# Two products of the next stage issued in the last turn of the stage before it

**Trace summary.** One profiled execution on the slowest core, in us unless ns is written; L12 is line 12 of the kernel. 1 busy time (PEld: TensorE's weight loads), 2 busy tenths in 40 slices (PEclk: granted clock), 3 DMA queues, 4 the chain that ended last, 5 costly groups with the idle time before them and its releaser, 6 DMA issues. The chain is left out here.

```text
span 1687.5 us, 25810 instructions
## 1 busy us (share of the span) xinstructions
PE 1552.6 (92%) x9770; PEld 1299.3 (77%) x9786; DVE 993.6 (59%) x1458; ACT 702.6 (42%) x1235; POOL 334.4 (20%) x247
## 2 busy tenths in 40 slices
PE   8999799997899999999899999889989689999990
PEld 8999688886777777777688888678868668888870
DVE  4433357775466666663343444443335689999995
ACT  3222233333345454443422232223452257777762
POOL 0333104441244443343100000000001010000005
PEclk8999899998999999999999999889999699999995
DMA  8322212220211111111333333516300989999944
GB/s 254 83 75 77 57 51 75 69 65 15 64 51 51 51 51 52 51 51 50 102 96 91 99 90 97 187 67 183 99 2 1 349 307 400 398 398 400 398 186 162
DMA packets 219730, 228.08 MB, mean 135 GB/s; under 512 B 9600, under 2 KB 165376, under 8 KB 219520
## 3 DMA queue, kind: packets, MB, share of 16 engines
q1 hardware_dynamic: 216336, 214.89, 38.9%
q0 software_dynamic: 3312, 12.06, 1.9%
HBM read 210.68 MB, written 16.25 MB: 134 GB/s over the span
## 5 line engine op out<-in xcount | busy, mean ns | idle before, releaser
L258 PE MATMUL bank<-xres_lo,ring_lo 128*128 128x512 f32 x1088 | 409.9, 413 | 5.0 <-DVE ring_lo L246 5.0
L258 PEld LDWEIGHTS bank<-xres_lo,ring_lo 128*128 128x128 f32 x1088 | 206.0, 189 | 49.5 <-DVE ring_lo L246 5.4
L258 PE MATMUL bank<-xT_lo,ring_lo 128*128 128x512 f32 x448 | 176.2, 393 | 0.0
L258 PE MATMUL bank<-m_yhi,ring_lo 128*128 128x512 f32 x384 | 123.9, 397 | 6.1 <-DVE yT_lo L1612 6.1
L241 ACT ACTIVATE ring_lo<-ring 128x1024 fp32r<-128x1024 f32 x80 | 84.3, 1057 | 89.6 <-PE bank L258 86.3
L246 POOL TENSOR_TENSOR ring_lo<-ring,ring_lo 128x1024 fp32r<-128x1024 f32 x36 | 85.9, 2386 | 152.1 <-ACT ring_lo L241 152.1
L273 PE MATMUL bank<-ring_lo,xres_lo 128*128 128x256 f32 x384 | 108.8, 283 | 0.0
L246 DVE TENSOR_TENSOR ring_lo<-ring,ring_lo 128x1024 fp32r<-128x1024 f32 x44 | 54.2, 1235 | 75.1 <-ACT ring_lo L241 74.6
L258 PE MATMUL bank<-yT_lo,ring_lo 128*128 128x512 f32 (+1 forms) x256 | 94.5, 369 | 0.0
L258 PEld LDWEIGHTS bank<-xT_lo,ring_lo 128*128 128x128 f32 x448 | 85.2, 190 | 11.7
L258 PEld LDWEIGHTS bank<-m_yhi,ring_lo 128*128 128x128 f32 x384 | 73.4, 191 | 22.9 <-issue 6.3
(11 more groups left out here) (475 smaller groups left out, 3946.2 us busy)
## 6 DMA issues: line engine op xcount, KB each, us to landing
ring<-in_mix_w_in SPq DMA_DIRECT2D x104, 512.0 KB, 3.9
yT<-in_moe_w_gate SPq DMA_DIRECT2D x8, 2048.0 KB, 12.8
yT<-in_moe_w_up SPq DMA_DIRECT2D x8, 2048.0 KB, 14.2
w<-in_moe_w_gate SPq DMA_DIRECT2D x8, 2048.0 KB, 14.8
yT<-in_moe_w_down SPq DMA_DIRECT2D x8, 2048.0 KB, 13.1
w<-in_moe_w_up SPq DMA_DIRECT2D x8, 2048.0 KB, 14.6
w<-in_moe_w_down SPq DMA_DIRECT2D x8, 2048.0 KB, 12.7
expert_rows<-e_ye SPq DMA_DIRECT2D x16, 512.0 KB, 10.1
```

Of the source, the lines that this page charges most:

```text
L258: ins = nc.tensor.matmul(psum[j % 2][:, 0:cols], a, b[:, k, :], start=(k + m == 0), stop=(k == KT - 1 and m == 2))
```

**Starting point.**

| what | value |
|---|---|
| time, median of 3 runs (range) | 1691.19 us (1688.66 to 1692.84) |
| the profiled execution | 1689.58 us, span 1687.5 us |
| TensorE busy | 1552.6 us (92% of the span) |
| VectorE, ScalarE, GpSimd busy | 993.6, 702.6, 334.4 us |
| mean granted TensorE clock | 0.956 of full speed |
| window 196 to 204 us: TensorE busy, clock | 1.97 us, 0.63 |
| window 204 to 208 us: TensorE busy, clock | 0.17 us, 0.50 |
| window 212 to 224 us: TensorE busy, clock | 12.00 us, 1.00 |
| window 412 to 416 us: TensorE busy, clock | 0.00 us, 0.63 |
| window 416 to 420 us: TensorE busy, clock | 0.88 us, 0.50 |
| window 424 to 428 us: TensorE busy, clock | 1.87 us, 0.50 |

**Computes.**

```python
def hybrid_mixer(x, w_in, ...):
    (gdn_qkv, gdn_z, gdn_a, gdn_b, ssd_xbc, ssd_z, ssd_dt,
     ret_q, ret_k, ret_v, ret_g, gate_logits) = split_columns(x @ w_in)
    y_gdn = gated_deltanet_branch(...)   # 8 heads: causal convolution of 4 taps, silu, gated delta rule, RMS norm
    y_ssd = ssd_branch(...)              # 4 groups: convolution, silu, decay attention, gate, RMS norm
    y_ret = retention_branch(...)        # 4 heads: rotary, decay attention, layer norm, gate
    merged = gates[0] * (y_gdn @ w_proj_gdn) + gates[1] * (y_ssd @ w_proj_ssd) + gates[2] * (y_ret @ w_proj_ret)
    return merged @ w_out

def ssd_branch(xbc, z, ...):
    xbc = silu(causal_depthwise_conv(xbc, conv_w, conv_b))
    ...
    y = y * silu(z)
    y = y.reshape(bsz, seq, SSD_GROUPS, SSD_INNER // SSD_GROUPS)
    y = y * rsqrt(mean(square(y), -1) + RMS_EPS)
    return y.reshape(...) * norm_w
```

**Patch.** The first two products of the state space stage are issued in the last turn of retention: one before the transposes of the normalized output and one after them. The first two of the delta-net are issued in the last turn of the state space stage, both before the transposes except the last of the second's 8 slices, which comes after them. Their splits move with them, and so do those of the third (for the state space stage of the fourth too): for the state space stage GpSimd makes the rests of products 0 and 1, VectorE those of 2 and 3 after its last gating; for the delta-net VectorE makes the rests of 0 and 1 ahead of the addition to `y` and that of 2 after the normalization. The next stage begins with products 2 and 3, which go to banks of their own, and the convolutions of products 0 and 1 can begin there at once. The buffer of the rounded weights (`hi4`) is allocated around both stages.

Product, buffers:

```diff
-            def features3(self, pe, j, i, hi, rhs_hi, rhs_lo, cols=S, rhs_split=None, k0=0, k1=KT):
+            def features3(self, pe, j, i, hi, rhs_hi, rhs_lo, cols=S, rhs_split=None, k0=0, k1=KT, bank=None):
 
 
                 if k0 == 0:
                     pe.wait_ge(lo_ready[j % 2], self.split_count(j, i))
-                    pe.wait_ge(g_free[j % 2], self.count(j, i))
+                    if bank is None:
+                        pe.wait_ge(g_free[j % 2], self.count(j, i))
+                bank = psum[j % 2] if bank is None else bank
                 for k in range(k0, k1):
                     if rhs_split:
                         rhs_split(k)
                     for m, (a, b) in enumerate(((hi[j % len(hi)][:, k, :], rhs_hi), (hi[j % len(hi)][:, k, :], rhs_lo), (ringlo[:, j, k, :], rhs_hi))):
-                        ins = nc.tensor.matmul(psum[j % 2][:, 0:cols], a, b[:, k, :], start=(k + m == 0), stop=(k == KT - 1 and m == 2))
+                        ins = nc.tensor.matmul(bank[:, 0:cols], a, b[:, k, :], start=(k + m == 0), stop=(k == KT - 1 and m == 2))
                 if k1 == KT:
                     ins.then_inc(g_ready[j % 2], 1)
...
+        gdn_hi = [ringlo[:, 4], ringlo[:, 5], ringlo[:, 4], ringlo[:, 5]]
...
+        both = ExitStack()
+        hi4 = both.enter_context(nc.sbuf_tensor("rs_hi", [P, 4, KT, P], f32r))
+        ssd_hi = [hi4[:, b] for b in (2, 3, 0, 1, 0, 1)]
...
-            hi6 = b2("hi", [P, 6, KT, P], f32r)
-            hi = [hi6[:, j] for j in range(6)]
+            hi2 = b2("hi", [P, 2, KT, P], f32r)
+            hi = [hi4[:, j] for j in range(4)] + [hi2[:, j] for j in range(2)]
```

In the retention stage, in the order TensorE, ScalarE, GpSimd, VectorE:

```diff
+                        else:
+                            ssd_g.features3(pe, 0, 0, ssd_hi, xsplit, xlo)
                         pe.wait_ge(q_["on_ready"], i + 1)
                         for a in range(2):
                             for n in range(NT):
                                 ins = nc.tensor.transpose(psum[3 + a][:, n * P:(n + 1) * P], on[:, n, a, :], ident)
                             ins.then_inc(q_["oT_psum"], 1)
+                        if not more:
+                            ssd_g.features3(pe, 1, 0, ssd_hi, xsplit, xlo)
...
-                        if more:
-                            for j in range(2):
+                        for j in range(2):
+                            if more:
                                 g.split_hi(act, j, i + 1, hi)
+                            else:
+                                ssd_g.split_hi(act, j, 0, ssd_hi)
...
                             for j in range(2, 6):
                                 g.split_hi(act, j, i + 1, hi)
+                        else:
+                            for j in range(2, 4):
+                                ssd_g.split_hi(act, j, 0, ssd_hi)
...
+                        else:
+                            for j in range(2):
+                                ssd_g.split_lo(pool, nc.gpsimd, j, 0, ssd_hi)
...
+                        if not more:
+                            for j in range(2, 4):
+                                ssd_g.split_lo(dve, nc.vector, j, 0, ssd_hi)
```

In the state space stage, in the order TensorE, ScalarE, VectorE:

```diff
-            hi4 = b2("hi", [P, 4, KT, P], f32r)
-            hi = [hi4[:, b] for b in (2, 3, 0, 1, 0, 1)]
+            hi = ssd_hi
+
+            def bank_of(j, i):
+
+                return psum[8 - j] if j >= 2 and isinstance(i, int) and i == 0 else psum[j % 2]
...
+                        else:
+                            gdn_g.features3(pe, 0, 0, gdn_hi, xsplit, xlo)
+                            gdn_g.features3(pe, 1, 0, gdn_hi, xsplit, xlo, k1=KT - 1)
                         pe.wait_ge(q_["on_ready"], i + 1)
                         for a in range(2):
                             for n in range(NT):
                                 ins = nc.tensor.transpose(psum[2 + a][:, n * P:(n + 1) * P], vk[:, n, a * P:(a + 1) * P], ident)
                             ins.then_inc(q_["oT_psum"], 1)
+                        if not more:
+                            gdn_g.features3(pe, 1, 0, gdn_hi, xsplit, xlo, k0=KT - 1)
                         if more:
                             for j in range(3, 4):
                                 g.features3(pe, j, i + 1, hi, xsplit, xlo)
                         pe.wait_ge(q_["y_done"], i * 2 + 2)
 
-                    for j in range(4):
-                        g.features3(pe, j, 0, hi, xsplit, xlo)
+                    for j in range(2, 4):
+                        g.features3(pe, j, 0, hi, xsplit, xlo, bank=bank_of(j, 0))
...
+                        else:
+                            gdn_g.split_hi(act, 0, 0, gdn_hi)
+                            gdn_g.split_hi(act, 1, 0, gdn_hi)
...
+                        else:
+                            gdn_g.wait_ready(act, 0, 0)
+                            gdn_g.split_hi(act, 2, 0, gdn_hi)
...
-                    for j in range(4):
-                        g.split_hi(act, j, 0, hi)
...
+                        if not more:
+                            for j in range(2):
+                                gdn_g.split_lo(dve, nc.vector, j, 0, gdn_hi)
...
+                        else:
+                            gdn_g.split_lo(dve, nc.vector, 2, 0, gdn_hi)
...
-                    for j in range(4):
-                        g.split_lo(dve, nc.vector, j, 0, hi)
```

In the delta-net stage, in the order TensorE, ScalarE, VectorE:

```diff
-            hi = [ringlo[:, 4], ringlo[:, 5], ringlo[:, 4], ringlo[:, 5]]
+            hi = gdn_hi
+
+            def bank_of(j, i):
+
+                return psum[j] if j >= 2 and isinstance(i, int) and i == 0 else psum[j % 2]
...
-                    for j in range(4):
-                        g.features3(pe, j, 0, hi, xhi, xlo)
+                    for j in range(2, 4):
+                        g.features3(pe, j, 0, hi, xhi, xlo, bank=bank_of(j, 0))
...
-                        g.split_hi(act, j, 0, hi)
                     for j in range(3):
                         tap(j, 0, True)
-                        if j < 2:
-                            g.split_hi(act, j + 2, 0, hi)
-                        else:
+                        if j == 0:
+                            g.split_hi(act, 3, 0, hi)
+                        elif j == 2:
                             g.split_hi(act, 0, 1, hi)
                         tanh(j, 0)
...
-                    for j in range(2):
-                        g.split_lo(dve, nc.vector, j, 0, hi)
                     for j in range(3):
-                        taps(j, 0, (lambda: g.split_lo(dve, nc.vector, j + 2, 0, hi)) if j < 2 else None)
+                        taps(j, 0, None if j else (lambda: g.split_lo(dve, nc.vector, 3, 0, hi)))
                         silu(j, 0, 0)
```

More of the change, by code:

```diff
@@ L378, in body @@
                         for half in range(2):
-                            g.pair_tokens3(pe, 2, half, i, hi6[:, 2:4], xsplit, xlo)
+                            g.pair_tokens3(pe, 2, half, i, hi4[:, 2:4], xsplit, xlo)
                         pe.wait_ge(q_["y_done"], i * 2 + 2)
@@ L413, in body @@
                             for half in range(2):
-                                g.pair_tokens3(pe, 0, half, i + 1, hi6[:, 0:2], xsplit, xlo)
+                                g.pair_tokens3(pe, 0, half, i + 1, hi4[:, 0:2], xsplit, xlo)
+                        else:
+                            ssd_g.features3(pe, 0, 0, ssd_hi, xsplit, xlo)
                         pe.wait_ge(q_["on_ready"], i + 1)
@@ L437, in _ @@
                     ins.then_inc(s_sm, 1)
-                    g.pair_tokens3(pe, 0, 0, 0, hi6[:, 0:2], xsplit, xlo)
+                    g.pair_tokens3(pe, 0, 0, 0, hi4[:, 0:2], xsplit, xlo)
                     pe.wait_ge(s_cum, 1)
@@ L443, in _ @@
                     ins.then_inc(s_sm, 1)
-                    g.pair_tokens3(pe, 0, 1, 0, hi6[:, 0:2], xsplit, xlo)
+                    g.pair_tokens3(pe, 0, 1, 0, hi4[:, 0:2], xsplit, xlo)
                     pe.wait_ge(s_a, 7)
@@ L741, in conv @@
                         g.wait_ready(act, j, i)
-                        nc.scalar.activation(acc[:, j, :], psum[j % 2][:, :], ACT.Identity, scale=cw_s[:, 3, ds(ch, 1)], bias=cb_s[:, ds(ch, 1)]).then_inc(q_["conv_acc"], 1)
+                        nc.scalar.activation(acc[:, j, :], bank_of(j, i)[:, :], ACT.Identity, scale=cw_s[:, 3, ds(ch, 1)], bias=cb_s[:, ds(ch, 1)]).then_inc(q_["conv_acc"], 1)
                         if j >= 2:
@@ L819, in conv @@
                         dve.wait_ge(q_["conv_acc"], i * 4 + (j + 1))
-                        p = psum[j % 2]
+                        p = bank_of(j, i)
                         for m in (1, 2):
@@ L895, in program @@
         end_phase()
+        both.close()
         mT, mlo = pair(mid, "mT", [P, KT, S])
@@ L1136, in tap @@
                             act.wait_ge(fm_done[j], i)
-                        nc.scalar.activation(acc[:, j, :], psum[j % 2][:, :], ACT.Copy, scale=cw_g[:, 3, ds(i + 8 * j, 1)]).then_inc(q_["conv_acc"], 1)
```

(8 more changed lines are left out.)

**Estimate beforehand.** TensorE, busy 92% of the span, was taken to bound the kernel, its idle time at both boundaries being on the path. 1691.2 - 9.5 (first boundary) - 13 (second) = 1668.7 us, predicted as 1669, range 1662 to 1678.

**Effect.** The edit saved 1.7% of the run time.

The changed kernel takes 1662.32 us (1660.21 to 1663.39) against 1689.93 us (1688.33 to 1692.84) of the kernel before, measured beside it: a ratio of 0.9833 with a 95% interval of 0.9815 to 0.9852, 27.6 us less. The profiled execution has a span of 1659.6 us, 27.9 less than the 1687.5 before.

A forecast was written before the change was run, and what follows sets the result against it.

The forecast's parts named there:

- the prediction's argument: Both boundaries: TensorE's idle time is on the path; four products of about 5.5 us move into it, no work removed.
- GpSimd stretching the convolutions: First boundary: GpSimd's decays now run beside the convolution and may stretch it, so 9.5 us counted instead of 10.5.
- a product of the delta-net that would wait for GpSimd's split: After the second boundary: the next filler needs a split GpSimd ends near 437, taking back 1 to 2 us.
- the transposes, which it left at their old 1.97 us: First boundary: product 1 follows the transposes and ends near 208.5; no shortening of the transposes was claimed.
- First boundary, put at 9.5 us: Retention to state space stage: first gate product at 228.5 instead of 238.99, 10.5 us, counted as 9.5.
- the convolutions as the prediction had it: Start of state space stage: four convolutions of about 3.9 us each, begun at 209.8, bind instead of TensorE's products.
- its 228.5: First boundary: predicted time of the first gate product, after the convolutions and two splits of 1.2 us, instead of 238.99.
- Second boundary, put at 13 us: State space stage to delta-net: products 2 and 3 end near 435.3 instead of 450.26, 15 us, counted as 13.
- the way to no gain: Both boundaries: moved splits delay normalization, products delay barriers, GpSimd stretches VectorE twofold: about 1692 us; 0.04 within 0.3%, 0.01 slower.

**Why the prediction was right on the mechanism and short on its size.**

**The main cause is that TensorE's waits around the two stage boundaries are filled with products that otherwise come after them.** Before, TensorE stood idle for 5.28 and 4.91 us around the end of retention and for 9.59 and 5.03 us around the end of the state space stage, 24.8 us in all. After, only the barriers are left, 1.01 and 1.85 us. The kernel went from 1689.93 to 1662.32 us. With all four products kept behind the barriers and only their splits ahead of them, it took 1686.66 us: the early products make 24 of the 27.6 us. That was the prediction's argument, and it held. The forecast of 1669 us, 22.5 us less, took too little for both boundaries. The terms that failed are the two that it took off, 1 us for GpSimd stretching the convolutions (measured 0.1) and 1 to 2 us for a product of the delta-net that would wait for GpSimd's split (measured none), and the transposes, which it left at their old 1.97 us (measured 1.04). It had no term for TensorE's clock falling behind the boundaries, which took 1.2 and 1.7 us back.

**First boundary, put at 9.5 us, measured 11.0.** The prediction had 10.5 us up to the first gate product and took one off for GpSimd's decays, which now run beside the convolutions. That step failed: GpSimd stretches one of their instructions by 0.1 us and the others not at all. Timeline of VectorE and GpSimd before, where VectorE made four splits beside the decays and two later without them:

```profile
204.65 6.03 POOL L788 TENSOR_TENSOR s_lla<-cst,la 128x512 f32<-128x512 f32 x4 [5.68 <-POOLq L175]
...
205.73 7.16 DVE L246 TENSOR_TENSOR ring_lo<-ring,s_hi 128x1024 fp32r<-128x1024 f32 x4 [2.08 <-ACT s_hi L241]
...
236.53 2.35 DVE L246 TENSOR_TENSOR ring_lo<-ring,s_hi 128x1024 fp32r<-128x1024 f32 x2
```

and after, where it convolves beside them (with the fourth convolution of ScalarE as the last row):

```profile
206.89 4.08 POOL L821 TENSOR_TENSOR s_lla<-cst,la 128x512 f32<-128x512 f32 x4 [9.69 <-POOLq L175]
...
207.70 1.53 DVE L855 SCALAR_TENSOR_TENSOR s_acc<-bank,cw_s,s_acc 128x511 f32<-128x511 f32 x2 [4.12 <-ACT s_acc L771]
...
210.72 0.80 DVE L863 SCALAR_TENSOR_TENSOR s_fm<-s_th,s_acc 128x512 f32<-128x512 f32 x1 [0.70 <-ACT s_th L775]
211.44 1.52 DVE L855 SCALAR_TENSOR_TENSOR s_acc<-bank,cw_s,s_acc 128x511 f32<-128x511 f32 x2
...
218.28 0.78 ACT L771 ACTIVATE s_acc<-bank,cb_s,cw_s 128x512 f32<-128x512 f32 x1 [0.18 <-PE bank L260]
```

A split reads two tiles of SBUF. Of the four, the longest took 2.07 us, while GpSimd was at work (up to 210.68 us), and the shortest 1.21; the two at 236.53, without GpSimd, took 1.22 each. A tap (one of the shifted multiply-adds of the convolution) reads a PSUM bank and one tile of SBUF, and two take 1.53 us beside GpSimd and 1.52 us once it is done, at 211.44. The last step of a convolution reads two tiles of SBUF again: the first, which begins while GpSimd still works (up to 210.97 us), takes 0.80 us, the other three 0.69. GpSimd itself needs 4.08 us instead of 6.03. The Trainium skill, GPSIMD Engine Reference, section Key points, says that GpSimd shares its SBUF interfaces with VectorE and contends with VectorE's instructions that have two SBUF inputs; these rows agree.

The prediction also left the transposes at their 1.97 us. With a product in front of them TensorE holds its full clock (1.00 from 196 to 204 us, where it was 0.63 before), and they take 1.04 us, 0.93 less. The convolutions begin 7.6 us after the transposes do and the second and third follow at 3.7 us instead of 3.9. The fourth comes 4.0 us behind the third, as it waits 0.18 us for its product: TensorE, and not the convolutions as the prediction had it, sets its start, by a hair. (The prediction's own figures, four convolutions of 3.9 us from 209.8 us and 2.4 us of splits, add up to 227.8 us and not to its 228.5. The 228.5 fits the trace before, in which 6.9 us lie between the start of the fourth convolution and the gate product. There the fourth product ended near 232 us, not at 231.5.) Up to the first gate product this makes 12.2 us. Of these, 1.2 go again, as that product runs at half clock for longer (clock 0.50 from 226 to 230 us, against 0.70 from 240 to 244 before).

**Second boundary, put at 13 us, measured 14.2.** The prediction had 15 us up to the delta-net's first transposes, and took 1 to 2 off for a filler (a product of the delta-net issued between its transposes) that would wait for GpSimd's split. Up to the transposes it was 14.2, because TensorE fell to half clock shortly after the barrier (0.57 from 412 to 416 us, TensorE busy throughout). And that filler didn't wait, for TensorE came later. Where only the second boundary was changed, both came out much as the prediction had them: full clock, 15.9 us up to the transposes, and then a delay of 1.14 us at that filler. The 0.9 us over the prediction's 15 are about what the transposes of the last turn gain at full clock, 1.04 us instead of 1.97.

**Outside the boundaries, put at nothing, measured 2.7 us in the trace.** 1.6 us of it lie ahead of retention's last transposes (the lead is 1.8 us just before the first changed instruction), and 1.1 behind the second boundary. The traces of the kernel before and of four variants spread there as well (199.3 to 201.2 us ahead of retention's last transposes, 1234.6 to 1239.3 behind the delta-net's first), those with and without the early products mixed, so it is no part of the change that I could show. Behind the second boundary TensorE is busy for 1141.1 to 1145.5 us on the same 7219 matmuls in these traces, so most of that spread is the length of the same matmuls. The time landed at the low edge of the range for three reasons: 2.7 us too little at the boundaries, these 2.7 us outside, which are luck, and the kernel before, which measured 1689.93 us beside the changed one and not the 1691.2 that the forecast started from.

**The banks of their own are needed for the full gain.** The prediction took them for granted. With the third and fourth product of each stage in the banks of the first two, TensorE waited 4.27 and 6.30 us for the first convolution to finish reading, the clock fell to 0.74 and 0.50, and the kernel took 1673.03 us, 10.7 more.

What the prediction named as the way to no gain, that the moved splits hold the normalization back, didn't come up at the first boundary (the transposes start 0.1 us late at most), and at the second the transposes start 11.76 us after the last products with the state instead of 11.10, the 0.7 us by which the two products overfill the wait.

**What to carry to other kernels.**

A barrier between stages is a place where the software pipeline of the stage is drained: the last turn has nothing to issue while the vector engines normalize. Give it the first products of the next stage, with their splits and with banks that nobody has to free, and count for each product whether the wait is longer than it: here 5.5 us of product for 5.28, and 10.4 for 9.6. Moving only the preparation ahead of the barrier gave 3.4 of 27.6 us: TensorE idles in front of the transposes as before, and what is put ahead of a barrier on a vector engine can hold the barrier itself (at the first boundary VectorE's splits ended at 205.4 us and TensorE's wait shrank by only 0.75 us).

**What the runs showed of the hardware that I had not expected.**

TensorE's clock isn't decided by the program alone. Thirteen executions of the kernel before took 1688.5 to 1692.8 us, the fastest at a mean granted clock of 0.958 and the slowest at 0.955. Four of the kernel with only the second boundary changed took 1671.1 and 1671.7 us, both at 0.963, and twice 1676.0 us, both at 0.960.

The traces show where such differences arise. In two kernels with the same instructions from the second boundary's last turn on, TensorE idled 1.85 us at the barrier and then dropped to 0.57 from 412 to 416 us, or idled 1.69 us and kept 1.00; the delta-net's start moved by 1.7 us. The start of the program shows something alike. Stretches of the kernel before, with the same small matmuls in each kernel:

```profile
12.00:16.00 4.00, 3.82 (x25) 3.82 (x25) 2.25 (x4) 1.78 (x3) 0.00 (x0) 0.71 1.16 341
16.00:20.00 4.00, 4.00 (x20) 4.00 (x21) 1.52 (x2) 0.81 (x1) 0.00 (x0) 0.50 1.10 338
```

and after:

```profile
12.00:16.00 4.00, 3.91 (x35) 3.91 (x36) 2.24 (x4) 1.84 (x4) 0.00 (x0) 1.00 1.18 339
16.00:20.00 4.00, 4.00 (x22) 4.00 (x21) 1.54 (x2) 0.83 (x1) 0.00 (x0) 0.52 1.08 341
```

Before, the clock falls near 13.8 us (matmuls there grow from 0.28 to 0.40 us), after near 16.1 us, and this carries through to the 1.6 us at retention's last transposes. The Trainium skill, TensorE: Matmul & The Clock Gate, section Part 1: The HAM clock gate (the "warmup" mystery), names two states of the gate, 1.2 and 2.4 GHz, and says that the number of slow matmuls before the clock first rises is run-variable, as it depends on the phase at the kernel's start. The rows agree on the two states: 0.50 and 1.00, with the values between them in stretches that hold a change. What varies in them is the moment of a fall, 13.8 or 16.1 us, in two different kernels. One profile of each kernel can't tell whether a given kernel always falls at the same moment, so differences of 1 to 3 us between two traces outside what was changed shouldn't be explained by the change.
